# Sampled tokens of a hybrid decoder step: the compressed-branch reduction and the choice of blocks in two halves, inside the sequence loops, with PSUM split 3+2+3

## The diff under test

`choose()` is split in four functions with an argument x, for sequences 0 to 3 and 4 to 7. For x = 0 they run in the first loop: importance and the sum of Z after sequence 4, the projection within sequence 5 ahead of its transposed probabilities, the mask after sequence 5. For x = 1 they run after `values` of sequences 0, 1 and 2 of the second loop. VectorE's part is split likewise. The PSUM rings go from 2, 2 and 4 banks (RX, RA, RD) to 3, 2 and 3. `p4` moves by 8 columns, `wpT` has memory of its own and `nmT` and `nmB` use that of `lq`. In the diff, the lines that VectorE ran between the loops are left out where removed; they are those of the new functions, for all 8 sequences at once.

```diff
@@ -1914,7 +1914,7 @@
         pcT = sb("pcT", [P, 2, 2 * R])
         PX = area[1][:, 0:1024].rearrange("p (m j c) -> p m j c", m=2, j=4)
         cnm, crs = sb("cnm", [R, 1]), sb("crs", [R, 1])
-        p4 = view(3, 4 * P, NB, SB)[0:R]
+        p4 = view(3, 4 * P + NB, NB, SB)[0:R]
         Z = view(4, 0, NB, P)
 
         s = sb("s", [64, NBLK])
@@ -1933,11 +1933,11 @@
         mx = sb("mx", [P, 2, 3])
         nm, rs = sb("nm", [P, NB, 2]), sb("rs", [P, NB, 2])
         pT = view(2, 0, 8, P)
-        wpT = area[4][:, 768:768 + P]
+        wpT = sb("wpT", [P, P])
         newT = sb("newT", [P, 2, R])
         O = area[0][:].rearrange("p (b x n) -> p b x n", b=NB, x=2)
-        nmT = sb("nmT", [2 * NB, R])
-        nmB = sb("nmB", [2 * NB, 4, R])
+        nmT = lq[0:2 * NB, 4, :]
+        nmB = lq[0:2 * NB, 0:4, :]
         wgt, part = sb("wgt", [P, NB, 2]), sb("part", [P, NB, 2])
         mixw = area[4][:, 0:512].rearrange("p (b x r) -> p b x r", b=NB, x=2)
         mixc = area[4][0:R, 512:768].rearrange("p (b r) -> p b r", b=NB)
@@ -1946,12 +1946,15 @@
         def keys(n):
             return [f"X{n}{h}{q}" for h in range(2) for q in range(4)] + ([f"wT{n - NB}"] if n >= NB else [])
 
-        RX = Ring([0, 1], [x for n in range(SEQS) for x in keys(n)])
-        RA = Ring([2, 3], [f"{x}{i}" for i in range(NB) for x in ("S2", "sc")] + [f"T0{i}" for i in range(NB)])
-        RD = Ring([4, 5, 6, 7], ["blk", "gate", "lq"] + [f"{x}{i}" for i in range(NB) for x in ("pT", "V0", "V1")]
-                  + ["imp", "ZT", "Oc0", "Oc1", "sel0", "sel1"]
-                  + [f"{x}{i}" for i in range(NB) for x in ("s0", "s1", "w", "T1", "T2", "O")]
-                  + ["nmT", "nmB", "sum", "tr"])
+        RX = Ring([0, 1, 2], [x for n in range(SEQS) for x in keys(n)])
+        RA = Ring([3, 4], [f"{x}{i}" for i in range(NB) for x in ("S2", "sc")] + [f"T0{i}" for i in range(NB)])
+        order = ["blk", "gate", "lq"]
+        for i in range(NB):
+            order += ["Oc0"] * (i == 5) + [f"{x}{i}" for x in ("pT", "V0", "V1")] + {4: ["imp0", "ZT0"], 5: ["sel0"]}.get(i, [])
+        for i in range(NB):
+            order += [f"{x}{i}" for x in ("s0", "s1", "w", "T1", "T2", "O")]
+            order += {0: ["imp1", "ZT1"], 1: ["Oc1"], 2: ["sel1"]}.get(i, [])
+        RD = Ring([5, 6, 7], order + ["nmT", "nmB", "sum", "tr"])
         x_filled, x_emptied, a_filled, a_emptied, d_filled, d_emptied = (
             sem("x_filled"), sem("x_emptied"), sem("a_filled"), sem("a_emptied"), sem("d_filled"), sem("d_emptied"))
         c_loaded, pt_loaded, pos_loaded, m_loaded = sem("c_loaded"), sem("pt_loaded"), sem("pos_loaded"), sem("m_loaded")
@@ -2072,6 +2075,8 @@
                 turn_keys(i + 1, 1)
                 if i == NB - 1:
                     turn_window(0)
+                if i == 5:
+                    project_values(0)
                 k = RD.at(f"pT{i}")
                 pe.wait_ge(d_emptied, k.free)
                 pe.wait_ge(p_ready, i + 1)
@@ -2094,35 +2099,37 @@
                     if half == 0:
                         ins.then_inc(v0_used, 1)
 
-            def choose():
-                k = RD.at("imp")
+            def importance(x):
+                k = RD.at(f"imp{x}")
                 pe.wait_ge(d_emptied, k.free)
-                pe.wait_ge(z_ready, NB)
-                for b in range(NB):
+                pe.wait_ge(z_ready, 4 * x + 4)
+                for b in range(4 * x, 4 * x + 4):
                     ins = pe.matmul(ps[0:64, k.bank, 0:SB], c["heads_in"][0:R, b, :], p4[:, b, :],
-                                    start=b == 0, stop=b == NB - 1)
+                                    start=b == 4 * x, stop=b == 4 * x + 3)
                 ins.then_inc(d_filled, 1)
-                k = RD.at("ZT")
+                k = RD.at(f"ZT{x}")
                 pe.wait_ge(d_emptied, k.free)
-                for b in range(NB):
-                    ins = pe.matmul(ps[:, k.bank, b * R:(b + 1) * R], Z[:, b, :], c["sum_rows"], start=True, stop=True)
+                for b in range(4):
+                    ins = pe.matmul(ps[:, k.bank, b * R:(b + 1) * R], Z[:, 4 * x + b, :], c["sum_rows"], start=True, stop=True)
                 ins.then_inc(d_filled, 1)
-                pe.wait_ge(d_emptied, RD.at("ZT").done)
-                for x in range(2):
-                    k = RD.at(f"Oc{x}")
-                    pe.wait_ge(d_emptied, k.free)
-                    for b in range(4):
-                        ins = pe.matmul(ps[0:R, k.bank, b * P:(b + 1) * P], ZT[:, 4 * x + b, :], g.blk[:, 1, :],
-                                        start=True, stop=True)
-                    ins.then_inc(d_filled, 1)
-                pe.wait_ge(ranked, 1)
-                for x in range(2):
-                    k = RD.at(f"sel{x}")
-                    pe.wait_ge(d_emptied, k.free)
-                    for b in range(4):
-                        ins = pe.matmul(ps[:, k.bank, b * NBLK:(b + 1) * NBLK], c["heads_out"][0:64, 4 * x + b, :],
-                                        rank[:], start=True, stop=True)
-                    ins.then_inc(d_filled, 1)
+
+            def project_values(x):
+                pe.wait_ge(d_emptied, RD.at(f"ZT{x}").done)
+                k = RD.at(f"Oc{x}")
+                pe.wait_ge(d_emptied, k.free)
+                for b in range(4):
+                    ins = pe.matmul(ps[0:R, k.bank, b * P:(b + 1) * P], ZT[:, 4 * x + b, :], g.blk[:, 1, :],
+                                    start=True, stop=True)
+                ins.then_inc(d_filled, 1)
+
+            def choice(x):
+                pe.wait_ge(ranked, x + 1)
+                k = RD.at(f"sel{x}")
+                pe.wait_ge(d_emptied, k.free)
+                for b in range(4):
+                    ins = pe.matmul(ps[:, k.bank, b * NBLK:(b + 1) * NBLK], c["heads_out"][0:64, 4 * x + b, :],
+                                    rank[:], start=True, stop=True)
+                ins.then_inc(d_filled, 1)
 
             def scores(i):
                 pe.wait_ge(x_emptied, RX.at(f"X{NB + i}13").done)
@@ -2232,7 +2239,10 @@
             turn_keys(0, 1)
             for i in range(NB):
                 compressed(i)
-            choose()
+                if i == 4:
+                    importance(0)
+                if i == 5:
+                    choice(0)
             for i in range(NB):
                 scores(i)
                 if i < NB - 1:
@@ -2241,6 +2251,12 @@
                     turn_window(i + 1)
                 weights(i)
                 values(i)
+                if i == 0:
+                    importance(1)
+                if i == 1:
+                    project_values(1)
+                if i == 2:
+                    choice(1)
             combine()
 
         @block.scalar
@@ -2288,9 +2304,9 @@
                 ins.then_inc(v_step, 1)
                 v.wait_ge(v_step, cnt.next())
 
-            v.sem_inc(x_emptied, 2)
+            v.sem_inc(x_emptied, 3)
             v.sem_inc(a_emptied, 2)
-            v.sem_inc(d_emptied, 4)
+            v.sem_inc(d_emptied, 3)
             v.memset(newT[:], 0.0).then_inc(v_step, 1)
             v.memset(vS[:], 0.0).then_inc(v_step, 1)
             v.memset(mx[:], -BIG).then_inc(v_step, 1)
@@ -2329,6 +2345,34 @@
                                 rep(g.posT[:, 0, :].rearrange("p (x j) -> p j x", x=2), 3, R), ALU.mult
                                 ).then_inc(lq_ready, 1)
 
+            def rank_blocks(x):
+                step(v.tensor_copy(s[:], c["force"][0:64, :]))
+                k = RD.at(f"imp{x}")
+                v.wait_ge(d_filled, k.full)
+                v.tensor_tensor(s[:, 0:SB], ps[0:64, k.bank, 0:SB], s[:, 0:SB], ALU.add).then_inc(d_emptied, 1)
+                v.wait_ge(d_emptied, k.done)
+                for n in range(TOP // 8):
+                    step(v.max(top[:], s[:]))
+                    step(v.match_replace(s[:], top[:], s[:], -1.0))
+                v.tensor_scalar(rank[:], s[:], 0.0, None, ALU.is_lt).then_inc(ranked, 1)
+                k = RD.at(f"ZT{x}")
+                v.wait_ge(d_filled, k.full)
+                v.tensor_copy(ZT[:, 4 * x:4 * x + 4, :].rearrange("p b r -> p (b r)"), ps[:, k.bank, 0:4 * R]
+                              ).then_inc(d_emptied, 1)
+
+            def take_values(x):
+                k = RD.at(f"Oc{x}")
+                v.wait_ge(d_filled, k.full)
+                v.tensor_copy(Oc[:, 4 * x:4 * x + 4, :].rearrange("r b e -> r (b e)"), ps[0:R, k.bank, :]
+                              ).then_inc(d_emptied, 1)
+
+            def mask_blocks(x):
+                k = RD.at(f"sel{x}")
+                v.wait_ge(d_filled, k.full)
+                v.tensor_scalar(SEL[:, 4 * x:4 * x + 4, :].rearrange("r b n -> r (b n)"), ps[:, k.bank, 0:4 * NBLK],
+                                -1.0, BIG, ALU.add, ALU.mult).then_inc(d_emptied, 1)
+                v.wait_ge(d_emptied, k.done)
+
             weigh_queries(0)
             v.wait_ge(pos_loaded, 16 * 16)
```

(15 more changed lines are left out.)

## The program it belongs to

```python
BATCH, SEQ, DEC_BATCH, DEC_SEQ, PAST_LEN, PAGE_SIZE = 1, 1024, 8, 4, 4096, 128
NSA_HEADS, NSA_KV_HEADS, NSA_HEAD_DIM, SEL_BLOCK, N_SELECT, WINDOW = 8, 2, 64, 64, 16, 512
...
    # compressed branch: kc, vc are compressed from the cached pages
    p_c = masked_softmax(jnp.einsum('bqghd,bcgd->bqghc', qg, kc), mask_c)
    o_c = jnp.einsum('bqghc,bcgd->bqghd', p_c, vc)
    # importance of each 64-token block, summed over the heads of a group
    imp = jnp.pad(p_c.sum(axis=3), ((0, 0), (0, 0), (0, 0), (0, n_blocks * SEL_RATIO - nc)))
    imp = imp.reshape(b, tq, NSA_KV_HEADS, n_blocks, SEL_RATIO).sum(axis=-1)
    score = jnp.where(valid[None, :, None, :], imp + FORCE_BONUS * forced[None, :, None, :], -1.0)
    _, idx = lax.top_k(score, min(N_SELECT, n_blocks))
    # attention within the chosen blocks, and within the sliding window
    k_s, v_s = gather_sel(idx)
    p_s = masked_softmax(jnp.einsum('bqghd,bqgmd->bqghm', qg, k_s), mask_s)
    o_s = jnp.einsum('bqghm,bqgmd->bqghd', p_s, v_s)
    p_w = masked_softmax(jnp.einsum('bqghd,bkgd->bqghk', qg, kw), mask_w)
    o_w = jnp.einsum('bqghk,bkgd->bqghd', p_w, vw)
    o = gt[..., 0:1] * o_c + gt[..., 1:2] * o_s + gt[..., 2:3] * o_w
```

## The kernel as it stood

| | before |
|---|---|
| time, median of 3 runs | 2217.33 us (2216.51 to 2223.64) |
| profiled execution, its own time | 2221.69 us |
| profiled execution, span | 2219.9 us |
| mean granted TensorE clock | 0.967 |
| TensorE busy | 2056.8 us (93% of the span) |
| VectorE busy | 875.0 us (39%) |
| ScalarE busy | 581.8 us (26%) |
| GpSimd busy | 131.2 us (6%) |

### Profiler output for the unedited kernel

How to read it: one execution, slowest core, us unless ns; L and a number is a source line. 1 busy time by engine, 2 the same in 40 slices (tenths; PEclk the granted TensorE clock), 3 DMA queues, 4 the chain that set the end, 5 groups by cost and what they waited for, 6 DMA issues and landing times. The chain is left out here.

```text
span 2219.9 us, 37574 instructions
## 1 busy us (share of the span) xinstructions
PE 2056.8 (93%) x16009; PEld 1383.3 (62%) x16009; DVE 875.0 (39%) x2213; ACT 581.8 (26%) x1473; POOL 131.2 (6%) x144
## 2 busy tenths in 40 slices
PE   8899999999999997799999999598878999999998
PEld 5566667676766665457777777454666666666543
DVE  3546454564655464102666667244320100100112
ACT  3323232332323232002444445233350000000000
POOL 1001010010101010000000000122220000000000
PEclk9899999998999998899999999799997999999999
DMA  4101011111111010402000000688784111120021
GB/s 137 38 21 40 20 41 31 33 37 30 31 30 49 2 31 18 153 10 70 11 20 10 1 10 1 206 296 297 254 313 152 34 34 33 43 56 0 0 68 60
DMA packets 121583, 151.20 MB, mean 68 GB/s; under 512 B 27865, under 2 KB 105089, under 8 KB 112865
## 3 DMA queue, kind: packets, MB, share of 16 engines
q1 hardware_dynamic: 110724, 76.78, 12.4%
q0 software_dynamic: 10704, 72.16, 9.1%
HBM read 136.83 MB, written 16.26 MB: 69 GB/s over the span
## 5 line engine op out<-in xcount | busy, mean ns | idle before, releaser
L842 PE MATMUL g_ps<-hT,W 128*128 128x352 f32 x1440 | 495.2, 473 | 0.2
L842 PEld LDWEIGHTS g_ps<-hT,W 128*128 128x128 f32 x1440 | 253.7, 192 | 99.1 <-issue 4.8
L2613 DVE SCALAR_TENSOR_TENSOR m_sg<-m_sg,m_ps 128x352 f32<-128x352 f32 x48 | 25.0, 521 | 361.0 <-PE m_ps L2553 361.0
L1626 PE MATMUL p_ps<-hT,Wpair 128*128 128x352 f32 x384 | 130.2, 468 | 1.3 <-DMA Wpair<-in_w_in_dram 0.6
L2565 PE MATMUL m_ps<-m_Wo,m_mixed 128*128 128x512 f32 (+1 forms) x288 | 124.0, 592 | 1.4 <-DVE m_mixed L2616 1.4
L2579 ACT ACTIVATE m_sg<-m_ps 128x352 f32<-128x352 f32 x48 | 22.3, 464 | 387.5 <-PE m_ps L2546 387.5
L2546 PE MATMUL m_ps<-hT,Wgates 128*128 128x352 f32 x384 | 117.7, 465 | 1.6 <-DVEq L2602 1.6
L2546 PE MATMUL m_ps<-hT,m_Wgates 128*128 128x352 f32 x384 | 115.6, 459 | 0.0
L2042 PE MATMUL s_ps<-identity,s_G 128*128 128x128 f32 x512 | 75.9, 291 | 27.3 <-ACT s_XT L2257 18.9
L2546 PEld LDWEIGHTS m_ps<-hT,Wgates 128*128 128x128 f32 x384 | 74.0, 193 | 43.1 <-issue 1.7
L2546 PEld LDWEIGHTS m_ps<-hT,m_Wgates 128*128 128x128 f32 x384 | 73.0, 190 | 40.6
(11 more groups left out here) (415 smaller groups left out, 3345.4 us busy)
## 6 DMA issues: line engine op xcount, KB each, us to landing
W<-in_w_in_dram SPq DMA_DIRECT2D x32, 512.0 KB, 3.8
n_x<-in_x_prompt_dram SPq DMA_DIRECT2D x8, 512.0 KB, 7.7
g_S<-in_state_gdn_dram SPq DMA_DIRECT2D x8, 512.0 KB, 5.4
out_dram<-g_S POOLq DMA_DIRECT2D x8, 512.0 KB, 3.8
Wpair<-in_w_in_dram SPq DMA_DIRECT2D x16, 256.0 KB, 4.0
Wgates<-in_w_in_dram SPq DMA_DIRECT2D x8, 512.0 KB, 5.2
m_Wgates<-in_w_in_dram SPq DMA_DIRECT2D x8, 512.0 KB, 4.7
m_Wo<-in_w_out_dram SPq DMA_DIRECT2D x1, 4096.0 KB, 14.5
```

Of the source, the lines that this page charges most:

```text
L842: ins = pe.matmul(ps[:, k.bank, 0:w], W[:, c_, kt, :], hT[:, kt, t0:t0 + w], start=kt == 0, stop=kt == KT - 1)
L1626: ins = pe.matmul(ps[:, fill_bank(n), 0:w], W[:, "qz".index(x), kt, :], hT[:, kt, t0:t0 + w], start=kt == 0, stop=kt == KT - 1)
```

## Timing with the edit

Faster: a run takes 1.1% less time than it did.

The changed kernel took 2192.18 us (median of 4 runs, 2189.76 to 2193.99) against 2216.92 us (4 runs, 2212.09 to 2223.64): 24.7 us less. The ratio is 0.9886, with a 95% interval of 0.9857 to 0.9914.

A forecast was written before the change was run, and what follows sets the result against it. TensorE, working in program order, was taken to set the stage's pace, with ScalarE the next limit. The terms 6 + 6 + 1 - 2 gave about 11 us less, so 2206 us, range 2200 to 2213 us.

The forecast's parts named there:

- the third PSUM bank for the transposed keys: Both loops: fewer TensorE waits for ScalarE's copies; 6 us, half of 13.3 us, in the second, perhaps 1 us in the first.
- The choice moved into the loops: Between the loops: waits go and matmuls run at the loops' clock, 13.1 us less about 7.2 us, so about 6 us gained.
- The fourth bank given up: Bank taken from the other PSUM ring: should cost nothing, its users being drained several microseconds ahead of reuse.
- The gathers as a counter-term of 2 us: Second loop: DMA share already 0.99 at 385 GB/s, so iterations can't shrink freely; 2 us taken off the gain.
- The strongest way to the other side: Second loop: gathers limit and VectorE's ranking delays sequence 1's exponentials, gap's gain lost; about 2221 us; slower given 0.05.

## Afterwards

### Why the prediction was right in direction and too small

**The main cause, and the step that failed: the third PSUM bank for the transposed keys.** TensorE fills a bank with four transposes, ScalarE copies it out, and TensorE may then fill it again; call this a handover. With the rings at 3, 2 and 3 banks alone and the choice left between the loops, the kernel took 2196.55 us against 2214.99 us: 18.4 us (by the interval 14 to 27 us) of the 23.3 us that the whole change gave on that chip. In the trace of the stage it is 14.9 us, of which the loops' shorter iterations make 12.8 us. The prediction put this term at 7 us: 6 in the second loop, as half of 13.3 us of recorded waits, and 1 in the first.

- The first loop is the part that failed. Its iterations fell from 14.14 to 13.23 us, 0.9 us each: 6.4 us over the seven periods that can be measured, about 7 us over 8 iterations, where 1 was given.
- The second loop's fell from 12.98 to 11.91 us. Over its 7 iterations with transposes that is 7.5 us against 6, near in size, but by luck. The 6 us counted on the waits of 1.38 us at ScalarE's exponentials, seven of them and 9.7 us of the 13.3, and these stayed at 1.38 us. What went were the 14 short waits, recorded at 3.6 us.

**Why it was mis-sized.** First, the waits of the first loop stood in the trace and did not go into the sum: 5.7 us in 23 waits of TensorE for ScalarE's copies, three in nearly every iteration, where "perhaps 1 us" was taken. With three banks all of them were gone. Second, idle times ahead of matmuls leave out a part of what a handover costs. With two banks, eight transposes followed eight others at 1.33 us; with three, sixteen took 1.92 us, which is 0.96 us for eight. A handover thus cost 0.37 us there, while the row showed a wait of 0.24 us: the modelled busy span, 1.09 us for eight, holds the tail of the last matmul, which overlaps the next one when nothing is awaited. In one turn of the first loop three handovers cost 1.40 us from start to start and showed 0.74 us of waits. Third, something was given back: TensorE now reached the transposes of the probabilities before VectorE had scaled them and waited 0.45 us there, so that turn got 0.89 us shorter and not 1.40 us. The Trainium skill, Perfetto Trace Analysis, section "Tensor Engine Instruction", says that a matmul's reported end is an estimate from its size, and that its semaphore is raised only after PSUM has acknowledged the writes. The rows agree on the first: sixteen transposes in a row are given 1.99 us, yet the next matmul starts after 1.92 us; when a write was acknowledged, no row shows. The same page, "Optimization Strategy", says that a gap which repeats on the engine that should be saturated can mean too few buffers, PSUM among them; here the short gaps repeated in every iteration, and one more bank took them away.

**The choice moved into the loops: right.** The prediction took 6 us, as 13.1 us between the loops less 7.2 us for the same matmuls at the loops' clock. With the choice alone the kernel gained 8.1 us by the medians of the runs (5 to 15 us by the interval of the ratio, 0.9931 to 0.9979) and 6.4 us in the trace, from the stage's first value gather to the merge's first matmul. The stretch of 13.1 us went; inside the loops 7.8 us came back in the changed kernel, 3.7 us in the first loop (periods of 15.72 and 14.40 us against 13.22 us) and 4.1 us in the second (13.66, 13.13 and 13.08 us against 11.91 us), so 5.3 us were gained. The work wasn't hidden: leaving the second half out brought the first two of those periods to 11.91 us.

**The fourth bank given up: right, as far as the traces show.** No run took this bank away by itself. In the second loop of the changed kernel one weight load waited 0.3 us for VectorE to empty a bank of the smaller ring, at the copy of the second half's Z; TensorE's matmuls show no such wait in either loop, and with the rings alone the loops run at the same pace as in the whole change.

**The gathers as a counter-term of 2 us: wrong.** With periods of 11.91 us the DMA share reached 1.00 at 402 GB/s, above the 0.99 and 385 GB/s that were taken for the wall; over 8.45 us of its second loop the kernel before had itself reached 403 GB/s. With the rings alone six periods in a row lay between 11.90 and 12.06 us. TensorE does wait for pages now and then, but no more than before: in the second loop 5.1 us before (3.0 us unexplained at the transposes, 2.1 us at the last values), 0.2 us in the changed kernel's first trace, 3.4 us in its second, 2.7 us with the rings alone.

**The strongest way to the other side** was that page-bound loops give back what the gap gave, and that the ranking on VectorE delays the exponentials of sequence 1. Neither happened: the loops kept their new periods, and TensorE's wait at the exponentials of sequence 1 stayed at 1.38 us. Only in the second loop's very first iteration, ahead of that ranking, was it 1.8 us.

**The sum.** With its terms as the traces give them it reads 5.3 + 7.5 + 7 - 0, about 20 us, against 23.3 and 24.7 us by the medians and 19.6 and 25.0 us in the stage, by two traces of the changed kernel against one of the kernel before. The rest wasn't isolated. Two candidates are in the traces: page waits, 4.9 us fewer in the first trace of the changed kernel than before but only 1.7 us fewer in the second, and the start of the stage, which moved by 3.0 us in untouched code.

### What to carry to other kernels

- Price a handover between two engines from start to start, against the same instructions where they run without one. Idle times ahead of matmuls leave out the tail that would have overlapped: here 0.24 us was shown for 0.37 us lost, and 0.74 us for the 1.40 us of three handovers in a turn.
- Ask for the waits of every loop that uses the ring, the busiest one too: a loop in which TensorE was busy for 89% (107.5 of 120.8 us) held 5.7 us of waits for ScalarE's copies and got 0.9 us of each 14.14 us shorter without them.
- Look at which waits a further bank can remove. Here the short ones at each refill went; the wait of 1.38 us while ScalarE was at other work stayed as it was.
- In-order work moved into a loop where its engine sets the pace is paid in full; the gain is what it waited for outside, and its slower clock there.

### What the runs showed of the hardware

- The choice's matmuls were busy for 9.76 us between the loops, at a granted clock of 0.74, and cost 7.8 us inside the changed loops at a clock of 0.98 to 1.00. With the rings alone, where the choice stayed between the loops, it took 14.41 us at a granted clock of 0.64 (1541.11 to 1555.52 us), against 13.08 us at 0.74 in the kernel before. In this one trace the stretch was thus 1.3 us longer at the lower clock, and the time from the first loop's last value gather to the second loop's first stayed about the same (26.76 us against 26.50 us). Why the clock was lower is open.
- The same program's waits for gathered pages in the second loop were 0.2 us in one execution and 3.4 us in another, while its waits for ScalarE's copies were 10.1 us in both. A single trace is thus no measure of a change in page waits of this size.
